# A two-block network on one core: the compressed branch of NSA attention in two halves of the heads, two score steps ahead of the last queries

## The chip, the cores and the metric

The kernel runs on one NeuronCore of a Trainium2 chip, in one launch. The metric is device time in microseconds, the median of three runs. Its engines are TensorE (PE in the profile, PEld its weight loads), VectorE (DVE), ScalarE (ACT), GpSimd (POOL) and SyncE (SP). Each runs its own queue in order; semaphores join them.

## The reference

One sequence of 256 tokens, width 1024, goes through two models, each of two layers: RG-LRU mixer, feed-forward, NSA attention, feed-forward; then feed-forward, S5, feed-forward, feed-forward, MoBA, feed-forward. All arithmetic is float32. The change touches only the NSA mixer. It has 16 heads in 4 groups, key width 96 and value width 64, and three branches:

```python
q = (u[..., :N_HEADS * D_QK] * (D_QK ** -0.5)).reshape(B, S, G, HPG, D_QK)
q_rope = apply_partial_rope(q)
...
s_c = jnp.einsum('tghd,cgd->tghc', qn_t, kc_b).astype(jnp.float32)
mask_c = (c_end[None, :] <= t[:, None])[:, None, None, :]
p_c = masked_softmax(s_c, mask_c)
o_c = jnp.einsum('tghc,cgv->tghv', p_c.astype(vc_b.dtype), vc_b)
...
return g_t[..., 0:1] * o_c + g_t[..., 1:2] * o_s + g_t[..., 2:3] * o_w
```

The compressed branch (`o_c`) attends with the unrotated queries to 15 compressed blocks of keys and values; the selected (`o_s`) and window (`o_w`) branches attend with rotated queries (`q_rope`, the first 24 of 96 dimensions). With 256 tokens both cover all causal keys.

## The kernel before

Weights stream from HBM in units of two "halves". For each half ScalarE makes the high part (`split_hi`, L941) and VectorE the low part (`split_lo`, L1337) four halves ahead of its use; a split into slot `half % 4` waits for `half_used`, so the split of half j + 4 starts only when TensorE has used half j. TensorE multiplies each half in three passes (L2080 to L2082).

In the NSA phase, halves 36 to 51 (numbered within the phase) give the queries: two halves make one unit u of two heads, kept from PSUM by VectorE (`q_s`, L1815), copied by ScalarE (`qr_s`, L1175), and rotated in place by GpSimd (L791 to L807: two small swap DMAs, then three instructions; in-order, the swap of unit u + 1 ahead of the rotation of unit u). Halves 52 on are the output projection.

The attention has 16 steps n: job n // 2 is a pair (group of 4 heads, block b of 128 queries), and the step's parity is the branch, selected or window. Even jobs (b = 0) have 128 keys and one PSUM bank of scores, odd ones 256 keys and two banks. TensorE's order is `scores(0)`, `scores(1)`, then for each n: `scores(n+2)` (L2294, L2297), what `at_step` holds, `outputs(job-1)` on even n (L2452, L2454), `turn(n)` (transposes of the probabilities, L2307). `scores(n)` waits for the exps of step n - 2. VectorE's order is `maxima(n)` (L1675, negation L1677), `factor(n-1)` (L1689, L1691, L1695), then what its `at_step` holds. ScalarE's is `exps(n)` (L1108), `keep(n-1)` (L1119), `at_step`.

The compressed branch of all 16 heads runs inside this: between `scores(1)` and step 0 TensorE makes the rows (`compressed_scores`, L2431), waits for ScalarE's copies of them (`rows_of_scores`, L1179) and turns them (L2437); VectorE does mask, maximum and subtraction at step 1 (L1824 to L1830), ScalarE the exponential (L1183), VectorE sum, gate and product at step 2 (L1834 to L1841), TensorE the transposes at step 2 (L2469), ScalarE the copies (L1188), and `outputs(0)` reads them (L2454).

## Time and profile before

| | |
|---|---|
| median of 3 runs | 1826.48 us (1826.48 to 1829.12) |
| the profiled execution | 1826.14 us, span 1824.2 us |
| mean granted TensorE clock | 0.987 of 2.4 GHz |
| TensorE busy | 96% of the span |
| VectorE, ScalarE, GpSimd busy | 72%, 47%, 22% |
| NSA attention, first scores to last outputs | 484.5 to about 566 us |

Times in rows are counted from the start of the span. A number in brackets is the idle time of the engine just before the instruction, with what ended it. A merged row gives the first start and, for some, the sum of its instructions.

### The profile page before, as it was taken

How to read it: one execution, taken by the hardware profiler on the slowest of the kernel's cores; microseconds unless marked ns; L12 is line 12 of the kernel's file. 1: busy time of each engine (PE TensorE's matmuls, PEld its weight loads, DVE VectorE, ACT ScalarE, POOL GpSimd, SP SyncE). 2: the span in 40 equal slices, each digit the busy share in tenths (PEclk: the TensorE clock that was granted, in tenths of full speed). 3: DMA queues.
4: the chain of work that ended last, by engine and by line, in shares of the span. 5: the costliest groups of instructions: out<-in, count | busy, mean ns of one | idle time of the engine just before them, and what ended most of it. 6: DMA issues, size and time to landing. Idle time of an engine off the chain costs nothing.

```text
span 1824.2 us, 32533 instructions
## 1 busy us (share of the span) xinstructions
PE 1749.9 (96%) x13222; PEld 1656.1 (91%) x13222; DVE 1315.3 (72%) x1663; ACT 863.6 (47%) x1133; POOL 399.8 (22%) x418
## 2 busy tenths in 40 slices
PE   7979999999899999989999989999999999999999
PEld 7969999898888999879998989999899989889998
DVE  7897889888666878788865757666566665666663
ACT  4855444345464544344445235444454435454442
POOL 0223012507803111640013203001200036430000
PEclk9989999999999999999999999999999999999999
DMA  7236567646402667755555434555355645325561
GB/s 314 87 104 213 185 214 259 213 165 223 145 1 76 216 228 270 236 173 187 195 201 205 152 119 149 197 189 210 132 188 183 223 145 179 136 99 184 184 228 49
DMA packets 50235, 321.88 MB, mean 176 GB/s; under 512 B 7473, under 2 KB 8817, under 8 KB 20049
## 3 DMA queue, kind: packets, MB, share of 16 engines
q1 hardware_dynamic: 37584, 286.58, 44.0%
q0 software_dynamic: 11104, 31.72, 5.5%
q10 hardware_dynamic: 1440, 2.10, 0.3%
q8 instruction: 75, 1.23, 0.3%
q14 instruction: 32, 0.25, 0.0%
HBM read 309.16 MB, written 10.09 MB: 175 GB/s over the span
## 4 chain that ended last, share of the span: by engine, by line
PE 81%; DVE 13%; ACT 3%; issue 2%; DMA 1%; POOL 1%; ACTq 0%; DVEq 0%; POOLq 0%
PE bank L2080 17%; PE bank L2081 17%; PE bank L2082 17%; PE bank L2086 14%; PE bank L2087 7%; DVE w_lo L1337 5%; ACT w_hi L941 1%; PE bank L2297 1%; PE bank L2452 1%; DVE hg_lo L1342 1%; DMA b_raw<-in_s_b 1%; PE bank L2307 1%; PE bank L2279 1%; PE bank L2566 1%; PE bank L2280 1%
## 5 line engine op out<-in xcount | busy, mean ns | idle before, releaser
L1337 DVE TENSOR_TENSOR w_lo<-raw,w_hi 128x1024 fp32r<-128x1024 f32 (+2 forms) x516 | 682.5, 1328 | 284.2 <-ACT w_hi L941 282.3
L941 ACT ACTIVATE w_hi<-raw 128x1024 fp32r<-128x1024 f32 (+2 forms) x516 | 563.8, 1096 | 655.3 <-PE bank L2082 407.3
L2080 PE MATMUL bank<-hg_hi,w_hi 128*128 128x256 f32 (+1 forms) x2672 | 766.0, 287 | 35.8 <-DVE hg_lo L1342 21.0
L2081 PE MATMUL bank<-hg_lo,w_hi 128*128 128x256 f32 (+1 forms) x2672 | 759.7, 284 | 0.0
L2082 PE MATMUL bank<-hg_hi,w_lo 128*128 128x256 f32 (+1 forms) x2672 | 759.5, 284 | 0.0
L2080 PEld LDWEIGHTS bank<-hg_hi,w_hi 128*128 128x128 f32 (+1 forms) x2672 | 514.1, 192 | 41.9 <-DVE w_lo L1337 21.9
L2081 PEld LDWEIGHTS bank<-hg_lo,w_hi 128*128 128x128 f32 (+1 forms) x2672 | 514.2, 192 | 0.3
L2082 PEld LDWEIGHTS bank<-hg_hi,w_lo 128*128 128x128 f32 (+1 forms) x2672 | 514.0, 192 | 0.0
L2086 PE MATMUL bank<-hid,w_hi 128*128 128x512 f32 x1056 | 373.1, 397 | 1.6 <-DVE h L1378 1.6
L2087 PE MATMUL bank<-hid,w_lo 128*128 128x256 f32 x1056 | 296.3, 281 | 0.0
L2086 PEld LDWEIGHTS bank<-hid,w_hi 128*128 128x128 f32 x1056 | 198.5, 188 | 50.0 <-DVE h L1378 1.9
L2087 PEld LDWEIGHTS bank<-hid,w_lo 128*128 128x128 f32 x1056 | 200.0, 189 | 0.0
L728 POOL TENSOR_TENSOR sumsq<-h 128x256 f32<-128x256 f32 x9 | 7.5, 830 | 593.4 <-DVE h L1378 593.4
L733 POOL TENSOR_TENSOR square<-h 128x256 f32<-128x256 f32 x63 | 78.0, 1238 | 177.0 <-DVE h L1378 177.0
L736 POOL TENSOR_TENSOR sumsq<-sumsq,square 128x256 f32<-128x256 f32 x63 | 72.5, 1150 | 4.9
L1375 DVE SCALAR_TENSOR_TENSOR h<-bank,h 128x256 f32<-128x256 f32 x80 | 33.5, 419 | 48.1 <-PE bank L2087 47.7
L1005 ACT ACTIVATE silu_s<-gate_s 128x512 f32<-128x512 f32 x66 | 41.1, 623 | 55.5 <-DVE gate_s L1493 55.5
L1009 ACT ACTIVATE hid<-hid_f 128x512 f32 (+1 forms) x66 | 41.8, 634 | 52.6 <-DVE hid_f L1500 52.6
L1497 DVE TENSOR_TENSOR up_s<-bank,rstd 128x512 f32<-128x512 f32 x66 | 45.4, 688 | 22.6 <-PE bank L2082 22.6
L1342 DVE SCALAR_TENSOR_TENSOR hg_lo<-h,vec,hg_hi 128x256 fp32r<-128x256 f32 x72 | 55.8, 783 | 6.2 <-ACT hg_hi L944 6.2
L1493 DVE TENSOR_TENSOR gate_s<-bank,rstd 128x512 f32<-128x512 f32 x66 | 45.4, 688 | 18.4 <-PE bank L2082 18.2
L1500 DVE TENSOR_TENSOR hid_f<-up_s,silu_s 128x512 f32<-128x512 f32 x66 | 45.7, 693 | 6.9
(408 smaller groups left out, 2076.4 us busy)
## 6 DMA issues: line engine op xcount, KB each, us to landing
raw<-in_w SPq DMA_DIRECT2D x186, 1024.0 KB, 4.8
raw<-in_w SPq DMA_DIRECT2D x48, 1408.0 KB, 6.1
raw<-in_q SPq DMA_DIRECT2D x14, 768.0 KB, 4.2
raw<-in_w SPq DMA_DIRECT2D x8, 768.0 KB, 4.1
b_rows<-in_s_b_rows POOLq DMA_DIRECT2D x8, 512.0 KB, 6.9
l_rows<-s_powers POOLq DMA_DIRECT2D x64, 64.0 KB, 8.1
s_ca<-cp_s POOLq DMA_DIRECT2D x8, 512.0 KB, 4.4
s_ba<-ba_s POOLq DMA_DIRECT2D x8, 512.0 KB, 6.6
```

The source lines that it names most:

```text
L733: pool.tensor_tensor(square[:, :], h[:, m, :], h[:, m, :], ALU.mult).then_inc(sq_step, 1)
L736: last = pool.tensor_tensor(sumsq[:, :], sumsq[:, :], square[:, :], ALU.add)
L941: act.activation(w_hi[s][:, 0:n], raw[r][:, c * n:(c + 1) * n], ACT.Copy).then_inc(hi_made, 1)
L1337: dve.tensor_tensor(w_lo[s][:, 0:n], raw[r][:, c * n:(c + 1) * n], w_hi[s][:, 0:n].bitcast(F32), ALU.subtract).then_inc(lo_made, 1)
L1342: dve.scalar_tensor_tensor(hg_lo[:, m, :], h[:, m, :], gain(gain_name, m), hg_hi[:, m, :].bitcast(F32), ALU.mult, ALU.subtract).then_inc(h ...
L1493: dve.tensor_tensor(two(gate_s[:, :]), two(gate[:, :]), twice(rstd), ALU.mult).then_inc(gate_scaled, 1)
L1500: dve.tensor_tensor(hid_f[:, :], up_s[:, :], silu_s[:, :], ALU.mult).then_inc(hidf_made, 1)
L2080: pe.matmul(psum, w_hi_ap, x_hi_ap, start=first, stop=False, **kw)
L2081: pe.matmul(psum, w_hi_ap, x_lo_ap, start=False, stop=False, **kw)
L2082: return pe.matmul(psum, w_lo_ap, x_hi_ap, start=False, stop=last, **kw)
L2086: pe.matmul(psum[:, :].rearrange("p (a t) -> p a t", a=2), w_hi_ap, x_pair, start=first, stop=False)
L2087: return pe.matmul(psum[:, 0:T], w_lo_ap, x_pair[:, 0, :], start=False, stop=last)
```

## The change

The compressed branch is done in two parts, heads 0 to 7 and heads 8 to 15, with half-sized instructions. Part 0's rows come after query half 44, its turning after half 46, VectorE's maxima at half 47 and probabilities at half 49; its last transposes stand between query halves 50 and 51. `scores(0)` and `scores(1)` stand ahead of query half 50. The last two halves are multiplied as the attention's "after scores" part, so ScalarE's and VectorE's splits of half 55, and the keeping and copying of query unit 7, move into steps 0 and 1. Part 1's rows and turning are at TensorE's steps 0 and 1, its maxima at VectorE's step 3, its probabilities at step 5, its transposes at TensorE's step 8. PSUM banks of the query units are exchanged, `kc_s` gets a tile of its own, and the rows of part 1 lie in an unused end of two raw weight tiles.

```diff
-NA_Q_BANKS = (2, 3, 0, 1, 0, 1, 2, 3)
-NA_Q_FREED = {4: 2, 5: 3, 6: 0, 7: 1}
+NA_Q_BANKS = (2, 3, 0, 1, 0, 2, 1, 3)
+NA_Q_FREED = {4: 2, 5: 0, 6: 3, 7: 1}
...
-        kc_s = prob[1][:, 0, 0:NG * 32]
-        sc_rows = prob[2].rearrange("p (e i) t -> p e i t", e=2)
+        kc_s = na.sb("kc_s", [P, NG * 32])
+        sc_rows = [[prob[2][:, i, :] for i in range(2)], [raw[i][:, HALF["w8"] * 2:HALF["w8"] * 2 + T] for i in range(2)]]
...
+                def rows_of_scores(part):
+                    act.wait_ge(sc_rows_done, part + 1)
+                    for i in range(2):
+                        act.activation(sc_rows[part][i], bank[4][:, T * i:T * i + T], ACT.Copy).then_inc(sc_rows_kept, 1)
+
+                def compressed_exps(part):
+                    act.wait_ge(sc_ready, part + 1)
+                    x = score_c[:, :, 8 * part:8 * part + 8, 0:NC]
+                    act.activation(x, x, ACT.Exp).then_inc(sc_exp, 1)
+
+                def compressed_probs(part):
+                    act.wait_ge(pc_turned, part + 1)
+                    act.activation(prob_c[:, :, 2 * part:2 * part + 2, :], bank[6][:, :].rearrange("p (b g q) -> p b g q", b=2, g=2),
+                                   ACT.Copy).then_inc(pc_kept, 1)
+
+                for j in range(51):
                     split_hi(half0 + j + SPLIT)
...
+                        copy_queries((j - 36) // 2)
+                    if j == 45:
+                        rows_of_scores(0)
+                    if j == 48:
+                        compressed_exps(0)
+
+                def first_steps():
+                    split_hi(half0 + 51 + SPLIT)
+                    compressed_probs(0)
+
+                def second_steps():
+                    copy_queries(7)
+                    rows_of_scores(1)
+
+                attention(att, {0: first_steps, 1: second_steps, 4: lambda: compressed_exps(1), 9: lambda: compressed_probs(1)})
...
+                def keep_queries(u):
+                    dve.wait_ge(half_used, half0 + 36 + 2 * u + 2)
...
+                def compressed_maxima(part):
+                    heads = slice(8 * part, 8 * part + 8)
+                    turned_c = bank[(5, 4)[part]]
...
+                    x, top = score_c[:, :, heads, 0:NC], cmp_max[:, :, heads]
+                    own(dve.tensor_reduce(top, x, AX.X, ALU.max))
+                    own(dve.tensor_scalar(top, top, -1e29, None, ALU.max))
+                    dve.tensor_tensor(x, x, top[:, :, :, None].broadcast_to([P, 2, 8, NC]), ALU.subtract).then_inc(sc_ready, 1)
+
+                def compressed_probs(part):
+                    heads = slice(8 * part, 8 * part + 8)
+                    x, den = score_c[:, :, heads, 0:NC], cmp_den[:, :, heads]
+                    dve.wait_ge(sc_exp, part + 1)
+                    own(dve.tensor_reduce(den, x, AX.X, ALU.add))
...
+                    g0 = gates_s[:, :, :].rearrange("p b (h s) -> p b h s", s=3)[:, :, heads, 0]
+                    own(dve.tensor_tensor(den, den, g0, ALU.mult))
+                    dve.tensor_tensor(x, x, den[:, :, :, None].broadcast_to([P, 2, 8, NC]), ALU.mult).then_inc(pc_made, 1)
...
-                attention(Attention("nsa"), {1: compressed_maxima, 2: compressed_probs})
+                        keep_queries((j - 36) // 2)
+                    if j == 47:
+                        compressed_maxima(0)
+                    if j == 49:
+                        compressed_probs(0)
+
+                attention(Attention("nsa"), {0: lambda: split_lo(half0 + 51 + SPLIT), 1: lambda: keep_queries(7),
+                                             3: lambda: compressed_maxima(1), 5: lambda: compressed_probs(1)})
...
+                def compressed_rows(part):
+                    pe.wait_ge(cmp_kept, 5)
+                    pe.wait_ge(proj_read, base + 15 + 4 * part)
+                    for e in range(2):
+                        for a in range(2):
+                            g = 2 * part + a
+                            last = pe.matmul(bank[4][64 * e + 32 * a:64 * e + 32 * a + 32, :].rearrange("p (i t) -> p i t", i=2),
+                                             kc_s[0:96, 32 * g:32 * g + 32], q_s[0:96, 4 * g + 2 * e:4 * g + 2 * e + 2, :], start=True, stop=True)
+                    last.then_inc(sc_rows_done, 1)
+
+                def compressed_turn(part):
+                    pe.wait_ge(sc_rows_kept, 2 * part + 2)
+                    for b in range(2):
+                        for i in range(2):
+                            last = pe.transpose(bank[(5, 4)[part]][:, P * (2 * b + i):P * (2 * b + i) + P], sc_rows[part][i][:, P * b:P * b + P],
+                                                na_tab[:, 3 * T:3 * T + P])
+                    last.then_inc(sc_done, 1)
+
+                def compressed_probs(part):
+                    pe.wait_ge(pc_made, part + 1)
+                    if part:
+                        pe.wait_ge(prob_kept, 12)
+                    for b in range(2):
+                        for a in range(2):
+                            g = 2 * part + a
+                            last = pe.transpose(bank[6][:, P * (2 * b + a):P * (2 * b + a) + P],
+                                                score_c[:, b, 4 * g:4 * g + 4, :].rearrange("p h n -> p (h n)"), na_tab[:, 3 * T:3 * T + P])
+                    last.then_inc(pc_turned, 1)
...
+                for j in range(36, 50):
+                    query_half(j)
+                    if j == 44:
+                        compressed_rows(0)
+                    if j == 46:
+                        compressed_turn(0)
...
-                        for g in range(NG):
-                            last = pe.matmul(bank[5 + e][32 * g:32 * g + 32, :].rearrange("p (i t) -> p i t", i=2), kc_s[0:96, 32 * g:32 * g + 32],
-                                             q_s[0:96, 4 * g + 2 * e:4 * g + 2 * e + 2, :], start=True, stop=True)
-                    last.then_inc(sc_rows_done, 1)
-                    pe.wait_ge(sc_rows_kept, 2)
-                    for b in range(2):
-                        for i in range(4):
-                            last = pe.transpose(bank[(7, 4)[b]][:, P * i:P * i + P], sc_rows[:, i // 2, i % 2, P * b:P * b + P],
-                                                na_tab[:, 3 * T:3 * T + P])
-                    last.then_inc(sc_done, 1)
...
 
                     group = att.step(n)[2]
                     pe.wait_ge(turned, turn_n["nsa"] + 4 + 2 * group + 2)
-                    if n < 2:
+                    if n < 4:
                         pe.wait_ge(mask_kept, 1)
-                        pe.wait_ge(proj_read, base + 16 + 2 * n)
...
-                attention(att, score, pv, step_waits, compressed_scores, {2: compressed_probs})
+                        pe.wait_ge(proj_read, base + 16 + n)
+
+                def last_queries():
+                    query_half(50)
+                    compressed_probs(0)
+                    query_half(51)
+
+                def kept_compressed(part):
+                    pe.wait_ge(pc_kept, part + 1)
+
+                attention(att, score, pv, step_waits, last_queries,
+                          {0: lambda: compressed_rows(1), 1: lambda: compressed_turn(1), 2: lambda: kept_compressed(0),
+                           4: lambda: pe.wait_ge(sc_ready, 2), 8: lambda: compressed_probs(1), 10: lambda: kept_compressed(1)})
```

The other removed lines are the former `compressed_maxima`, `compressed_probs` and `rows_of_scores` for all heads at once, of the same operations.


## Rows read from the trace of the kernel before

**Rows 1.** the page: busy time of each engine, share of the span, instructions.

```profile
PE 1749.9 (96%) x13222; PEld 1656.1 (91%) x13222; DVE 1315.3 (72%) x1663; ACT 863.6 (47%) x1133; POOL 399.8 (22%) x418
```

**Rows 2.** busy us of PE, PEld, DVE, ACT, POOL in two stretches; clock, DMA.

```profile
484.54:512.90 28.36, 21.47 (x138) 17.27 (x137) 22.67 (x40) 16.24 (x54) 14.82 (x14) 0.88 0.20 73
493.00:494.00 1.00, 1.00 (x7) 1.00 (x6) 0.00 (x0) 0.80 (x6) 1.00 (x2) 0.50 0.15 27
```

**Rows 3.** TensorE's timeline behind the queries: start, us, instruction, idle before it.

```profile
484.54 0.39 PE L2294 MATMUL bank<-mask_s 128*128 128x512 f32 x1
...
485.58 0.47 PE L2294 MATMUL bank<-mask_s 128*128 128x512 f32 x1
...
488.11 1.92 PE L2431 MATMUL bank<-q_s,prob 96*32 96x512 f32 x16 [1.16 <-DVE q_s L1815]
492.46 1.67 PE L2437 MATMUL bank<-na_tab,prob 128*128 128x128 f32 x8 [2.44 <-ACT prob L1179]
...
507.42 0.43 PE L2452 MATMUL bank<-prob_t,v_sel 128*64 128x128 f32 x2 [0.69 <-ACT prob_c L1188]
...
509.15 1.09 PE L2307 MATMUL bank<-na_tab,prob 128*128 128x128 f32 x8
...
511.51 1.06 PE L2307 MATMUL bank<-na_tab,prob 128*128 128x128 f32 x8
512.90 0.47 PE L2294 MATMUL bank<-mask_s 128*128 128x512 f32 x1 [0.33 <-ACT prob L1108]
...
515.27 0.65 PE L2452 MATMUL bank<-prob_t,v_sel 128*64 128x128 f32 x4
...
521.90 0.47 PE L2294 MATMUL bank<-mask_s 128*128 128x512 f32 x1
...
523.19 0.43 PE L2452 MATMUL bank<-prob_t,v_sel 128*64 128x128 f32 x2
```

**Rows 4.** ScalarE's timeline beside the queries.

```profile
467.96 0.85 ACT L941 ACTIVATE w_hi<-raw 128x768 fp32r<-128x768 f32 x1 [1.06 <-PE bank L2082]
470.50 0.63 ACT L1175 ACTIVATE qr_s<-q_s 96x512 f32<-96x512 f32 x1 [1.70 <-DVE q_s L1815]
...
479.18 1.06 ACT L941 ACTIVATE w_hi<-raw 128x1024 fp32r<-128x1024 f32 x1 [0.84 <-PE bank L2082]
```

**Rows 5.** the chain that ended last, steps 0 and 2: start, us, what.

```profile
489.93 1.50 ACT prob L1108 x8
...
500.78 1.94 ACT prob L1108 x8
```

**Rows 6.** VectorE's timeline, 463 to 504 us.

```profile
464.82 0.68 DVE L1815 SCALAR_TENSOR_TENSOR q_s<-bank,rstd 96x512 f32<-96x512 f32 x1
...
488.59 1.17 DVE L1677 TENSOR_SCALAR sb_small<-sb_small 128x4 f32<-128x4 f32 x1
...
494.17 0.72 DVE L1824 TENSOR_TENSOR score_c<-bank,na_tab 128x240 f32<-128x240 f32 x2 [1.60 <-PE bank L2437]
...
496.58 1.67 DVE L1830 TENSOR_TENSOR score_c<-score_c,cmp_max 128x480 f32<-128x480 f32 x1
...
501.66 0.65 DVE L1834 TENSOR_REDUCE cmp_den<-score_c 128x32 f32<-128x480 f32 x1
...
503.18 0.66 DVE L1841 TENSOR_TENSOR score_c<-score_c,cmp_den 128x480 f32<-128x480 f32 x1
```

**Rows 7.** GpSimd's timeline, the queries' rotations.

```profile
488.46 1.27 POOL L805 TENSOR_TENSOR raw<-q_s,na_tab 24x512 f32<-24x512 f32 x1
...
491.60 0.54 POOL L791 DMA_DIRECT2D raw<-q_s  x1 [0.55 <-POOL qr_s L807]
```

**Rows 8.** VectorE by line and shape, 436 to 568 us: busy, mean ns | idle.

```profile
L1695 DVE TENSOR_TENSOR prob<-prob,sb_small 128x1024 f32<-128x1024 f32 x8 | 9.8, 1225 | 0.3
L1337 DVE TENSOR_TENSOR w_lo<-raw,w_hi 128x1024 fp32r<-128x1024 f32 x4 | 6.2, 1564 | 3.9 <-ACT w_hi L941 3.9
...
L1677 DVE TENSOR_SCALAR sb_small<-sb_small 128x4 f32<-128x4 f32 x16 | 5.3, 334 | 0.6
```

More of the change, by code:

```diff
@@ L1149, in hi_of_blocks, with copy_queries @@
                     act.activation(dst[:, :, :], src[:, :, :], ACT.Copy).then_inc(blkhi_made, 1)
-                for j in range(52):
+                def copy_queries(u):
+                    act.wait_ge(proj_read, base + 11 + u + 1)
+                    act.activation(qr_s[0:96, 2 * u:2 * u + 2, :], q_s[0:96, 2 * u:2 * u + 2, :], ACT.Copy).then_inc(q_copied, 1)
+                def rows_of_scores(part):
[11 more added lines that the diff above has]
+                for j in range(51):
                     split_hi(half0 + j + SPLIT)
@@ L1740, in nsa_phase @@
                            3: ks_s[0:96, 0:2, :], 4: ks_s[0:96, 2:4, :], 5: kw_s[0:96, 0:2, :], 6: kw_s[0:96, 2:4, :]}
+                def keep_queries(u):
+                    dve.wait_ge(half_used, half0 + 36 + 2 * u + 2)
+                    dve.scalar_tensor_tensor(q_s[0:96, 2 * u:2 * u + 2, :], two(bank[NA_Q_BANKS[u]][0:96, :]), 96.0 ** -0.5,
+                                             rstd[0:96, None, :].broadcast_to([96, 2, T]), ALU.mult, ALU.mult).then_inc(proj_read, 1)
+                def compressed_maxima(part):
+                    heads = slice(8 * part, 8 * part + 8)
+                    turned_c = bank[(5, 4)[part]]
+                    dve.wait_ge(sc_done, part + 1)
+                    dve.wait_ge(pads_zero, 2)
+                    several([dve.tensor_tensor(score_c[:, b, heads, 0:NC].rearrange("p (g e i) n -> p e g i n", g=2, e=2)[:, :, :, i, :],
+                                               turned_c[:, P * (2 * b + i):P * (2 * b + i) + P].rearrange("p (e g n) -> p e g n", e=2, g=2)[:, :, :, 0:NC],
+                                               na_tab[:, NA_CMASK + NC * b:NA_CMASK + NC * b + NC][:, None, None, :].broadcast_to([P, 2, 2, NC]), ALU.add)
+                             for b in range(2) for i in range(2)])
+                    x, top = score_c[:, :, heads, 0:NC], cmp_max[:, :, heads]
+                    own(dve.tensor_reduce(top, x, AX.X, ALU.max))
+                    own(dve.tensor_scalar(top, top, -1e29, None, ALU.max))
+                    dve.tensor_tensor(x, x, top[:, :, :, None].broadcast_to([P, 2, 8, NC]), ALU.subtract).then_inc(sc_ready, 1)
@@ L1742, in nsa_phase @@
                 spills_done(dve, len(PREP_TILES[0]))
                 own(dve.memset(kc_raw[:, :, :], 0.0))
-                for j in range(52):
+                for j in range(51):
                     split_lo(half0 + j + SPLIT)
@@ L2393, in nsa_phase, with query_half @@
                     last.then_inc(half_used, 1)
-                for j in range(36, 52):
+                def compressed_rows(part):
[24 more added lines that the diff above has]
+                    last.then_inc(pc_turned, 1)
+                def query_half(j):
                     u = (j - 36) // 2
```

56 lines of the change are left out of this document (3 added, 53 removed).

## The prediction, made before the change was run

> **What bounds the kernel now.** The first part of the page says that TensorE is busy for 96% of the span, VectorE for 72% and GpSimd for 22% [rows 1]. So a gain can come only from the few stretches in which TensorE stands idle or runs at the lower clock, and I looked for them where the change acts, in the NSA phase. In the query halves TensorE's timeline has no gap. From 484.54 to 512.90, which is from the end of the queries to the scores of step 6, it is busy for 21.47 of 28.36 us, at a granted clock of 0.88; inside it are stretches at 0.50 [rows 2], the lower level, 1.2 GHz. A mean of 0.88 over 28.36 us at two levels of 1 and 0.5 means 6.8 us at the lower one; it came in two stretches, each just behind idle time of TensorE, so one of them costs at most 1.7 us. After 512.90 the steps follow each other nearly without a gap, so whatever has been won or lost there by then stays until the end.
>
> TensorE's timeline names the gaps [rows 3]. After the scores of steps 0 and 1 (1.04 us each, 484.54 to 485.58) it waits 1.16 us for the last `q_s`, works 1.9 us on the compressed rows, waits 2.44 us for ScalarE's copies of them, then transposes. Ahead of the outputs of job 0 it waits 0.69 us for the copied compressed probabilities. In the same stretch VectorE goes through the whole compressed maxima (494.17 to 498.25, 4.1 us) and probabilities (501.66 to 503.84, 2.2 us) [rows 6].
>
> **How I cost the change.** All the same work remains. What moves is its order, on four in-order queues, so I walk through the new order with the durations of before. The comparison point is the start of `scores(6)`, 512.90 us before. Query halves end 2.805 us apart (the ScalarE splits behind halves 45 and 49 start at 467.96 and 479.18, four halves apart [rows 4]); so half 44 is out at 464.90. Eight transposes cost 0.9 us and four 0.45; a two-bank `scores` costs 2.37 (512.90 to 515.27), a one-bank one 1.29 (521.90 to 523.19), `outputs(0)` 1.73 (507.42 to 509.15) [rows 3].
>
> 1. `compressed_rows(0)` stands behind half 44 and needs `keep_queries(3)`, which ends at 465.50 [rows 6]: a new gap of 0.7. Half of the 1.9 us of matmuls brings TensorE to 466.5, and half 46 is out at 472.1.
> 2. `compressed_turn(0)` needs `rows_of_scores(0)`, which stands on ScalarE behind `copy_queries(4)`. That copy ends at 471.13 before [rows 4], hence at 472.7 with the 1.6 us of shift, and two 256-wide copies (I estimate 0.35 each from the 0.63 of a 512-wide one) end at 473.4. A new gap of 1.3, then 0.45: half 49 is out at 482.3.
> 3. Scores 0 and 1 run in front of half 50, which is out at 487.2. `compressed_probs(0)` then needs VectorE to have done, from 477.8: the split of half 51 (1.3), `keep_queries(5)` (0.65), the maxima of half the heads (1.9: the 4.1 us less 1.8 of holds, see below, less a saving of 0.4 in the shorter rows), the splits of 52 and 53 (a 1024-wide one averages 1.56 [rows 8]; the second starts only when ScalarE has done its part at 484.1), `keep_queries(6)` (0.65) and the probabilities of half the heads (1.8). This ends at 488.5: a gap of 1.3, then 0.45, and half 51 is out at 491.75.
> 4. Here the change does not do what it seems to. `maxima(0)` is behind the split of half 54 in VectorE's queue, and ScalarE can make that split only when half 50 is used. So the scores of step 0, done at 483.3, wait until 489.9; maxima (a reduction, 0.65 for this size [rows 6], and a negation) end at 491.2, `exps(0)` (1.50 [rows 5]) at 492.7. `scores(2)` follows with a gap of 1.0 and ends at 495.1.
> 5. `compressed_rows(1)` needs `keep_queries(7)`, and that stands behind the split of half 55, whose ScalarE part (1.06 [rows 4]) stands behind `exps(0)`: 493.7, split 494.95, `maxima(1)` 495.8, `factor(0)` 496.8, keep 497.45. A gap of 2.4, at the place where before 2.44 was lost to ScalarE's copies.
> 6. Rows 0.9, `turn(0)` 0.45, `scores(3)` 2.37, the second turning 0.45, `turn(1)` 0.45: 502.1. ScalarE needs, from the end of `turn(0)`, a keep, a copy, two rows and `exps(2)` (1.94 [rows 5]): 502.75, a gap of 0.65. Then `scores(4)`, `outputs(0)`, `turn(2)`, `scores(5)`: 507.95. The wait of 0.69 ahead of the outputs is gone.
> 7. `turn(3)` needs `factor(3)`, and VectorE has `compressed_maxima(1)` in front of it: `maxima(3)` to 502.85, `factor(2)` (0.35 and 1.22 [rows 8]) 504.4, compressed maxima 506.3, `maxima(4)` 507.15, `factor(3)` 508.7, if nothing holds VectorE.
>
> **The hold.** VectorE's negation of four numbers at 488.59 took 1.17 us and ended at 489.76, when GpSimd's rotation instruction of 488.46 ended (489.73) [rows 6, 7]; the mean over all 16 such negations is 0.33 [rows 8]. The subtraction of 496.58 took 1.67, and the multiplication of the same shape at 503.18 took 0.66, when GpSimd had finished its rotations [rows 6]. The reduction beside them took 0.65. A hold costs between nothing and 1.27 us, the length of GpSimd's instruction. The change moves holds to a bad place: the last swap needs `copy_queries(7)`, so it starts at 500.2 instead of 491.60 [rows 7], and the last two rotations (six instructions of 1.27) run beside step 7, which has six instructions of the exposed kind. Its end is thus between 508.7 and 511.0. The rows do not say which instructions will be caught, so I take the middle, 509.9. `turn(3)` ends at 510.8 and `scores(6)` starts there: 2.1 us earlier than before.
>
> The Trainium skill has the same behaviour as a rule ("SBUF — State Buffer", Who interferes with whom): VectorE and GpSimd share a pair of ports as an exclusive lock, and whoever starts first blocks the other for its whole instruction. By that rule any of the exposed instructions may pay a whole rotation instruction, which is the second rival; the row of 488.59 agrees, and the sum above uses the row.
>
> **Sum.** -2.1 to `scores(6)`; +0.45 for the second half's transposes at step 8, which before were inside the stretch; the compressed probabilities and exps of the second half fall into steps 4, 5 and 9, where VectorE idles and ScalarE waits for `turn`, at no cost (without that cover 2.2). The walk runs at full clock. The gap ahead of `turn(3)` may bring the lower clock: between nothing and 1.2 us (`scores(2)` and `turn(0)` at the lower clock stretched by about that), and I take 0.6. Total -1.05 us. The profiled execution took 1826.14, 0.34 below the median of the runs, so the median goes from 1826.48 to about **1825.5**. Within the forecast case step 7 may move by 1.1 and the clock by 0.6: 1823.8 to 1827.2. A change of 0.2% (3.65 us) is about what this kernel's measurement can tell from none.
>
> **Rivals.**
> - *The cover holds (faster).* VectorE is free of holds in steps 3 to 7: step 7 ends at 508.7, steps 3 to 5 another 0.7 earlier, the clock stays up: -3.5. If moreover the dip behind the attention's last step does not come back, up to 1.7 more: 1821.3. For it: the mean negation of 0.33 shows that most were not held. Against it: the wide splits average 1.56, where a multiplication of as many elements takes 1.22 [rows 8], and by the walk GpSimd rotates up to 493 and again from 501.
> - *GpSimd's holds take over (slower).* Place: the chain of steps 3 to 7, where some 13 exposed instructions follow each other. I have charged 2.9 us; each further hold costs about 0.65. If all ten others are caught it is +6.5, 1832; it ends slower than before by 0.2% from the seventh on. Against it: of 16 negations before, with a mean of 0.33, only a few can have been held [rows 8].
> - *The clock.* The gaps of steps 3, 5 and 7 each bring a stretch at the lower level as the two of before, at up to 1.7 each: -1.65 + 5.1 = +3.5, 1830. Against it: the queries around the gap of step 3 keep TensorE dense.
>
> **Chances.** Forecast case 0.50 (all within 0.2%); cover holds 0.28 (0.19 of it beyond 0.2%); holds 0.12 (0.06 slower beyond 0.2%); clock 0.10 (0.04 beyond). That gives faster 0.19, same 0.71, slower 0.10. The range leaves out about one in ten at each side: 1821.8 to 1829.2.
>
> **What would show it.** In the profile after: gaps of TensorE of about 0.7 and 1.3 us behind halves 44 and 46; `maxima(0)` some 6 us after the scores it reads; a wait on `q_s` ahead of the second compressed rows of 2 to 3 us; the last swap about 8 us later; `scores(6)` 1 to 3 us earlier than 512.9 and nothing changed behind. If `maxima(0)` runs before half 50 ends, step 4 is wrong, and the gain would be several us more. If `factor(3)` ends after 511, step 7 was sized too small. If a difference appears elsewhere, as in the MoBA phase, it is the clock's and not this walk's.

## The result: slower by 0.2%, and the profile after

| | before | after |
|---|---|---|
| median of 20 runs each, us | 1825.41 | 1829.74 |
| lowest to highest, us | 1818.34 to 1829.12 | 1823.64 to 1834.44 |
| profiled execution, us (span) | 1826.14 (1824.2) | 1826.87 (1825.1) |

The ratio after/before is 1.0022, 95% interval 1.0012 to 1.0031. The forecast was 1825.5 with a range to 1829.2: the time is 4.2 us above the one and 0.5 above the other, on the side that had a chance of 0.10. A second set of 11 runs, beside 27 of before, gave 1827.03 against 1824.74, ratio 1.0007 [0.9996, 1.0017]. Runs of one kernel lie up to 11 us apart. The means of the two sets agree better than the medians: they are 3.8 us above before in the first set (1828.92 against 1825.16) and 3.3 in the second (1827.98 against 1824.72). The change gains nothing, and costs some 3.5 us in the mean; in the second set alone the ratio can't be told from one. The forecast also started too high: it took 1826.48 for the kernel before, 1.1 us above the median of 20 runs.

The page after shows the same work as [rows 1]:

```profile
PE 1748.2 (96%) x13222; PEld 1653.7 (91%) x13222; DVE 1315.9 (72%) x1677; ACT 863.5 (47%) x1136; POOL 401.8 (22%) x418
```

What differs is the NSA stretch. I measure it from the start of the fourth `q_s` on VectorE (464.82 before, in [rows 6], and 464.62 after) to the first addition to `h` of the NSA projection (568.80 and 573.42), and call it S: **103.98 us before, 108.80 after, +4.8**. The profiled spans differ by 0.9 only: outside S the clock was at the lower level for 7 us longer in the execution of before (37.7 against 30.7 us, from the mean granted clocks of 0.9868 and 0.9878). I estimate that at 2 to 3 us, from what the two profiles of before show below (1.3 to 1.6 us for 3.4 us). So the spans alone would have hidden the effect.

TensorE's timeline after, from the same place as [rows 3] (start, us, instruction, idle before it and what ended it). These are all the gaps up to the scores of step 6, with the first scores and those of step 6:

```profile
465.44 1.06 PE L2425 MATMUL bank<-q_s,kc_s 96*32 96x512 f32 x8 [0.59 <-DVE q_s L1760]
474.11 0.66 PE L2433 MATMUL bank<-na_tab,prob 128*128 128x128 f32 x4 [1.82 <-ACT prob L1158]
...
484.58 0.39 PE L2319 MATMUL bank<-mask_s 128*128 128x512 f32 x1
...
490.17 0.66 PE L2444 MATMUL bank<-na_tab,score_c 128*128 128x128 f32 x4 [0.37 <-DVE score_c L1788]
...
495.97 0.77 PE L2319 MATMUL bank<-mask_s 128*128 128x512 f32 x1 [2.34 <-ACT prob L1108]
...
500.58 1.06 PE L2425 MATMUL bank<-q_s,kc_s 96*32 96x512 f32 x8 [0.55 <-DVE q_s L1760]
...
505.88 0.47 PE L2319 MATMUL bank<-mask_s 128*128 128x512 f32 x1 [0.57 <-ACT prob L1108]
...
514.95 1.97 PE L2332 MATMUL bank<-na_tab,prob 128*128 128x128 f32 x8 [3.83 <-DVE prob L1711]
516.57 0.78 PE L2319 MATMUL bank<-mask_s 128*128 128x512 f32 x1
```

Every wait that the walk (the seven steps of the prediction) named is there, each with the releaser that it named, and their sum is 10.1 us against 9.3 in the walk. Yet `scores(6)` starts at 516.57 and not at 510.8. The stretch table shows where the rest lies. First before, then after, in two stretches each: to the first scores and to `scores(6)`; then one short stretch of after. The columns are those of [rows 2]: busy us of PE, PEld, DVE, ACT, POOL, granted clock, DMA.

```profile
464.82:484.54 19.72, 19.72 (x172) 19.72 (x170) 11.15 (x11) 8.35 (x11) 17.81 (x16) 1.00 0.53 176
464.82:512.90 48.08, 41.19 (x307) 36.99 (x306) 33.82 (x51) 24.59 (x64) 32.64 (x29) 0.93 0.34 115
```

```profile
464.62:484.58 19.96, 17.56 (x134) 16.29 (x133) 9.26 (x16) 7.82 (x11) 13.73 (x14) 0.91 0.42 148
464.62:516.57 51.95, 41.89 (x303) 37.13 (x301) 34.06 (x62) 23.63 (x64) 33.79 (x29) 0.90 0.30 107
...
475.40:478.80 3.40, 3.40 (x18) 3.40 (x17) 0.38 (x1) 0.00 (x0) 3.32 (x3) 0.51 0.37 149
```

The first of after's two long stretches runs to the first scores, the second to `scores(6)`. Up to `scores(6)` TensorE idles for 10.1 us (51.95 less 41.89), before for 6.9. So of the 3.9 us that after is longer up to there, 3.2 are waits and 0.7 are TensorE's busy time, with 10.4 us at the lower clock against 6.8. The prediction named only 4.3 of before's 6.9: [rows 3] leave out the second longest wait, 1.75 us ahead of the transposes of step 1, behind which the clock of before fell for the second time (0.51 from 503.0 to 506.1):

```profile
501.80 0.66 PE L2307 MATMUL bank<-na_tab,prob 128*128 128x128 f32 x4 [1.75 <-DVE prob L1695]
```

The clock of after is no better than before, 0.90 against 0.93, though the long waits of before are gone: it falls for 3.4 us at 475.4, just behind the gap of 1.82 between the query halves, at 495.9 behind the gap of 2.34, and at 513.0, in the gap of 3.83, for 6.8 us. In S that makes 13.6 us at the lower level, 1.2 GHz, against 10.2 before. The queries, which before had a clock of 1.00, now have 0.91.

The long last wait is made on VectorE. Its timeline in steps 0 to 4, and below it GpSimd's:

```profile
490.99 2.14 DVE L1353 TENSOR_TENSOR w_lo<-raw,w_hi 128x1024 fp32r<-128x1024 f32 x1 [0.88 <-ACT w_hi L941]
493.05 0.68 DVE L1691 TENSOR_REDUCE sb_small<-bank 128x4 f32<-128x512 f32 x1
...
496.81 1.23 DVE L1353 TENSOR_TENSOR w_lo<-raw,w_hi 128x1024 fp32r<-128x1024 f32 x1 [2.52 <-ACT w_hi L941]
...
506.16 1.10 DVE L1707 TENSOR_TENSOR sb_small<-sb_small,gates_s 128x4 f32<-128x4 f32 x1
507.30 1.22 DVE L1711 TENSOR_TENSOR prob<-prob,sb_small 128x1024 f32<-128x1024 f32 x1
...
509.72 1.44 DVE L1775 TENSOR_TENSOR score_c<-score_c,cmp_max 128x240 f32<-128x240 f32 x1
...
511.79 0.51 DVE L1693 TENSOR_SCALAR sb_small<-sb_small 128x4 f32<-128x4 f32 x1
...
512.42 1.22 DVE L1707 TENSOR_TENSOR sb_small<-sb_small,gates_s 128x4 f32<-128x4 f32 x1
```

```profile
503.68 0.55 POOL L791 DMA_DIRECT2D raw<-q_s  x1 [8.08 <-ACT qr_s L1153]
...
505.96 1.28 POOL L805 TENSOR_TENSOR raw<-q_s,na_tab 24x512 f32<-24x512 f32 x1
507.32 2.33 POOL L807 TENSOR_TENSOR qr_s<-raw,raw 24x512 f32<-24x512 f32 x1
509.62 1.27 POOL L802 TENSOR_TENSOR raw<-raw,na_tab 24x512 f32<-24x512 f32 x1
510.86 1.42 POOL L805 TENSOR_TENSOR raw<-q_s,na_tab 24x512 f32<-24x512 f32 x1
512.35 1.25 POOL L807 TENSOR_TENSOR qr_s<-raw,raw 24x512 f32<-24x512 f32 x1
```

A multiplication of four numbers a row that takes 0.16 to 0.17 us when GpSimd is idle takes 1.10 and ends at 507.26, where GpSimd's instruction of 505.96 ends (507.24). The one of 512.42 ends at 513.64, GpSimd's of 512.35 at 513.60. With the 1.44 (0.41 without GpSimd) and the 0.51 (0.17) this is 3.4 us of holds in front of one `factor(3)`. The reductions and reciprocals between them took no longer than elsewhere (0.68 at 511.08, 0.17 at 512.22). The last swap starts at 503.68, where before it was 491.60 [rows 7].

### The profile page after: what moved, and what is told of

It reads as the page before. It is cut to its first block, busy times and chain, and to the rows that moved or that the text cites. A ratio compares the mean times of both kernels' runs of the same rounds, so it can differ in the third digit from the quotient of the medians.

```text
span 1825.1 us, 32556 instructions
## 1 busy us (share of the span) xinstructions
PE 1748.2 (96%) x13222; PEld 1653.7 (91%) x13222; DVE 1315.9 (72%) x1677; ACT 863.5 (47%) x1136; POOL 401.8 (22%) x418
## 4 chain that ended last, share of the span: by engine, by line
PE 80%; DVE 13%; ACT 3%; issue 1%; DMA 1%; POOL 1%; ACTq 0%; DVEq 0%; POOLq 0%
PE bank L2105 17%; PE bank L2106 17%; PE bank L2107 17%; PE bank L2111 14%; PE bank L2112 7%; DVE w_lo L1353 5%; ACT w_hi L941 1%; PE bank L2322 1%; PE bank L2498 1%; DVE hg_lo L1358 1%; PE bank L2332 1%; DMA l_rows<-s_powers 1%; PE bank L2304 1%; PE bank L2613 1%; PE bank L2305 1%
```

## The experiments

Each kernel is timed beside runs of before on the same chip; S is from its profile, and "low" is the time within S at which the clock was granted at the lower level.

| kernel | S, us | low, us | median (before), us | ratio [95%] |
|---|---|---|---|---|
| before_again | 105.06 | 13.6 | 1824.86 (1824.74) | 1.0000 [0.9988, 1.0013] |
| changed_again | 106.92 | 6.8 | 1827.03 (1824.74) | 1.0007 [0.9996, 1.0017] |
| no_query_gaps | 104.17 | 6.8 | 1826.15 (1825.46) | 1.0005 [0.9993, 1.0018] |
| maxima_first | 104.34 | 6.8 | 1827.06 (1825.46) | 1.0009 [0.9999, 1.0019] |
| late_part_1 | 107.54 | 13.6 | 1828.63 (1825.46) | 1.0011 [0.9998, 1.0024] |
| scores_behind | 112.38 | 13.6 | 1831.57 (1825.46) | 1.0035 [1.0023, 1.0048] |
| gaps_filled | 105.71 | 3.4 | 1826.93 (1823.98) | 1.0014 [1.0005, 1.0023] |
| rotate_late | 109.72 | 13.6 | 1829.36 (1823.98) | 1.0037 [1.0023, 1.0050] |
| scores_only | 103.94 | 13.6 | 1826.15 (1823.98) | 1.0007 [0.9997, 1.0017] |
| three_moves | 100.05 | 3.4 | 1822.74 (1823.98) | 0.9996 [0.9985, 1.0007] |
| splits_out | 98.54 | 3.4 | 1820.36 (1824.74) | **0.9963 [0.9950, 0.9977]** |
| splits_out_behind | 103.56 | 6.8 | 1826.71 (1824.74) | 1.0011 [1.0000, 1.0022] |

**no_query_gaps** puts the compressed rows and their turning each one query half later, behind halves 45 and 47:

```diff
-                    if j == 44:
+                    if j == 45:
                         compressed_rows(0)
-                    if j == 46:
+                    if j == 47:
                         compressed_turn(0)
```

> The first half's rows stand behind query half 45 and its turning behind half 47, so TensorE should not wait inside the queries. Theory A (the change loses by the gaps it opens in the queries, 0.59 and 1.82 us in the profile after, and by the lower clock granted just behind the second one, 1.7 us at most): 2 to 4 us less than the changed kernel, no stretch at 1.2 GHz between 466 and 485 us. Rival B (the loss is all in the attention's first steps, where VectorE is the late one): VectorE's order is unchanged there, so what is won in the queries is waited for again ahead of the scores of step 2; less than 1 us.

Both gaps and the fall of the clock behind them are gone, and S is 104.17, 4.6 less than after (2.7 less than changed_again). The gaps that are left are 0.67 ahead of the transposes of the compressed probabilities, 1.15 ahead of `scores(2)`, 2.18 ahead of the second compressed rows, and 1.98 and 2.08 ahead of `turn(2)` and `turn(3)`. Beside changed_again, which has as much low clock in S, what went is mainly the 2.4 us of waits. The mean of its runs is 1.4 us above before, where the changed kernel's are 3.8 and 3.3 above. So these 2.4 us of waits in dense matmuls are the larger part of what the change costs, and with them out the kernel cannot be told from before.

**maxima_first** takes the splits of halves 54 and 55 from in front of `maxima(0)` in the queues of ScalarE and VectorE: that of 54 goes to step 1 (ScalarE's part to the end of step 0), that of 55 to step 2.

```diff
-                attention(Attention("nsa"), {0: lambda: split_lo(half0 + 51 + SPLIT), 1: lambda: keep_queries(7),
+                def second_steps():
+                    keep_queries(7)
+                    split_lo(half0 + 50 + SPLIT)
+
+                attention(Attention("nsa"), {1: second_steps, 2: lambda: split_lo(half0 + 51 + SPLIT),
                                              3: lambda: compressed_maxima(1), 5: lambda: compressed_probs(1)})
```

> VectorE and ScalarE make the splits of halves 54 and 55 behind the maxima and exps of steps 0 and 1 instead of ahead of them. Theory B (splits in front of the first maxima are what makes TensorE wait 2.34 us ahead of the scores of step 2, and the keeping of the last query unit late): the first maxima move from 493.05 to about 490.5, the gap of 2.34 us shrinks below 0.5, the lower clock at 496 us goes; 3 to 5 us less than the changed kernel. Theory A: this leaves the gaps in the queries, and the maxima of step 3 still come late; under 1.5 us.

TensorE's gaps behind the queries:

```profile
498.84 0.47 PE L2323 MATMUL bank<-mask_s 128*128 128x512 f32 x1 [0.58 <-ACT prob L1108]
...
506.28 1.97 PE L2336 MATMUL bank<-na_tab,prob 128*128 128x128 f32 x8 [4.35 <-DVE prob L1711]
```

The gap of 2.34 ahead of `scores(2)` and the one ahead of the second compressed rows are gone, as step 4 of the walk says they must be. But a wait of 4.35 stands ahead of `turn(2)`, and the clock falls in it (0.51 from 504.6 to 511.4): VectorE now waits in step 2 for the split that was put there. The wait has moved with the split, and little is gained: 3 to 5 us were expected of theory B, and the ratio of 1.0009 lies between the two sets of the changed kernel.

**late_part_1** moves VectorE's `compressed_maxima(1)` from step 3 to 4 and `compressed_probs(1)` from 5 to 6, out of the way of `factor(3)`:

```diff
-                                             3: lambda: compressed_maxima(1), 5: lambda: compressed_probs(1)})
+                                             4: lambda: compressed_maxima(1), 6: lambda: compressed_probs(1)})
```

> The second half's maxima move from VectorE's step 3 to step 4 and its probabilities from step 5 to step 6, behind the factor that the transposes of step 3 wait for. Theory C (the second half's maxima in front of that factor make the gap of 3.83 us and the two stretches of lower clock behind it, 513 to 520 us): the gap shrinks by the 2.6 us that the four compressed instructions took, and one lower stretch at least goes; 3 to 5 us less than the changed kernel. Rival (GpSimd's rotations hold VectorE there whatever it does): the gap stays over 2.5 us, under 1.5 us gained.

The gap of 3.83 becomes two, 1.59 ahead of `turn(2)` and 1.54 ahead of `turn(3)`: together 0.7 less. S is 107.54, between the two profiles of the changed kernel. The compressed maxima are out of the way, but GpSimd now holds the wide multiplication of `factor(2)` (2.25 us at 509.78, where it takes 1.22 alone) and three small instructions. So the rival, GpSimd's holds, fits better than theory C.

**scores_behind** puts the first two steps' scores back behind the last query half and leaves the rest as changed:

```diff
+                if att.nsa:
+                    after_scores()
                 scores(0)
                 scores(1)
-                if after_scores:
+                if after_scores and not att.nsa:
                     after_scores()
```

> The scores of steps 0 and 1 go back behind the last query half; all else as changed. If running them early is worth anything, TensorE's 2.1 us of scores now lie behind half 51 and the first maxima, at 493.05 in the changed kernel, wait for them until about 494.3: 1 to 2 us more than the changed kernel. If they are worth nothing, because the first maxima are held by a split anyway, the time is the same within 0.5 us.

S grows to 112.38. The scores had been the cover of the compressed probabilities, whose transposes now wait for 3.47 instead of 0.37. Against after, each beside its own runs of before, the ratio rises from 1.0022 to 1.0035, some 2.4 us (5.1 from the 1.0007 of the second set).

**gaps_filled** is the changed kernel with matmuls whose result nobody reads (256 columns, constant tiles) in the waits: three ahead of the first turning, four behind query half 51, eight ahead of `turn(3)`. What is computed stays the same, and no wait is taken away. Each such matmul is two records in the trace.

```diff
+                    if att.nsa and n == 3:
+                        pe.wait_ge(prob_kept, kept_at(att, n))
+                        for _ in range(8):
+                            pe.matmul(bank[6][:, 0:T], ones_d[:, :], sumsq[:, :], start=True, stop=True)
...
                 def compressed_turn(part):
+                    if part == 0:
+                        fill(bank[7], 3)
                     pe.wait_ge(sc_rows_kept, 2 * part + 2)
...
                     query_half(51)
+                    fill(bank[7], 4)
```

> The changed kernel with idle TensorE time filled by matmuls that nobody reads: three products of 256 columns in front of the wait of 1.82 us in the queries, four in front of the 2.34 us ahead of the scores of step 2, eight inside the 3.83 us ahead of the transposes of step 3. No wait is shortened and no order changed; the results are the same. Theory D (the lower clock behind these gaps, not only the gaps, makes the loss): none of the stretches at 1.2 GHz at 475, 496 and 513 us is there, 3 to 6 us less than the changed kernel. Rival (the gaps alone are the loss, and other engines set the pace at either clock): within 1 us of the changed kernel, or slower by what does not fit.

TensorE's timeline, first the fill and the waits, then the stretch table:

```profile
471.66 1.46 PE L2435 MATMUL bank<-sumsq,ones_d 128*128 128x256 f32 x6
473.63 0.66 PE L2443 MATMUL bank<-na_tab,prob 128*128 128x128 f32 x4 [0.52 <-ACT prob L1158]
...
489.00 0.66 PE L2454 MATMUL bank<-na_tab,score_c 128*128 128x128 f32 x4 [1.23 <-DVE score_c L1788]
...
497.76 1.06 PE L2429 MATMUL bank<-q_s,kc_s 96*32 96x512 f32 x8 [1.36 <-DVE q_s L1760]
...
503.06 0.47 PE L2319 MATMUL bank<-mask_s 128*128 128x512 f32 x1 [0.58 <-ACT prob L1108]
...
508.35 3.72 PE L2330 MATMUL bank<-sumsq,ones_d 128*128 128x256 f32 x16
512.13 1.09 PE L2336 MATMUL bank<-na_tab,prob 128*128 128x128 f32 x8
512.98 0.47 PE L2319 MATMUL bank<-mask_s 128*128 128x512 f32 x1
```

```profile
464.14:482.56 18.42, 17.31 (x142) 15.77 (x141) 9.31 (x16) 6.98 (x11) 12.94 (x14) 1.00 0.42 140
464.14:512.98 48.84, 44.44 (x333) 39.04 (x332) 33.31 (x60) 23.55 (x64) 33.45 (x29) 1.00 0.33 114
```

The clock stays at 1.00 up to `scores(6)`, and that stretch is 48.84 us where after has 51.95, with 10.4 us at the lower level in it: **3.1 us are the clock's**, in these two profiles. The second profile of the changed kernel has 50.02 us there with 3.4 us at the lower level, so only 1.2 us are the clock's in that one. In the means over all runs filling gained about 1 us: 2.6 above before, where the changed kernel is 3.8 and 3.3 above. The expectation of 3 to 6 us was too high. The 11 runs lie within 2.9 us (1824.87 to 1827.77), where the 20 of the changed kernel spread over 10.8 and the 11 of its second set over 9.4; the long runs are gone and the shortest is no shorter. It is still 0.14% slower than before, so the clock is not the whole cost, and by the means it is the smaller part. And it shows the walk without the clock: `turn(3)` starts at 512.13 although nothing else is late.

**rotate_late** makes GpSimd's last swap and the last two rotations wait until TensorE has turned the probabilities of step 4, so that nothing holds VectorE in steps 2 to 4:

```diff
+                    if late and i == 7:
+                        pool.wait_ge(prob_turned, sub_n["nsa"] + 5)
```

> The last swap and the last two rotations on GpSimd wait for the transposes of step 4, so they no longer run beside VectorE's steps 2 to 4. Theory E (GpSimd's instructions hold VectorE there: five of its rows in the profile after are 0.35 to 1.1 us longer than their like, 3.3 us together): the gap of 3.83 us ahead of the transposes of step 3 shrinks by about 2.5 us, and one lower stretch may go; 2.5 to 4 us less than the changed kernel. Rival (VectorE is late there by its own work, the maxima of the second half): under 1 us.

```profile
512.90 1.09 PE L2334 MATMUL bank<-na_tab,prob 128*128 128x128 f32 x8 [1.20 <-DVE prob L1713]
...
527.98 1.09 PE L2334 MATMUL bank<-na_tab,prob 128*128 128x128 f32 x8 [2.14 <-DVE prob L1713]
...
531.72 1.97 PE L2334 MATMUL bank<-na_tab,prob 128*128 128x128 f32 x8 [0.68 <-DVE prob L1713]
```

The wait of 3.83 ahead of `turn(3)` is 1.20, and none of VectorE's instructions on four numbers a row there takes longer than 0.18 (the reductions aside), so 2.6 us were the holds' share at that place; 2.14 and 0.68 come back ahead of `turn(6)` and `turn(7)`, beside which GpSimd now rotates. S is 109.72 and the ratio 1.0037. The holds are real, but the six GpSimd instructions have to run somewhere, and at neither of the two places tried has VectorE's chain room for them.

**scores_only** is the kernel before with the scores of steps 0 and 1 ahead of query half 50 and the exchanged banks, the compressed branch in one piece behind the queries:

```diff
-                for j in range(36, 52):
+                for j in range(36, 50):
+                    query_half(j)
...
+                    query_half(50)
+                    query_half(51)
...
-                    if n < 2:
+                    if n < 4:
...
-                        pe.wait_ge(proj_read, base + 16 + 2 * n)
+                        pe.wait_ge(proj_read, base + 16 + n)
```

> The kernel before with one part of the change alone: banks exchanged and the scores of steps 0 and 1 ahead of query half 50, the compressed branch in one piece as before. VectorE does its splits in its loop up to half 55 and keeps the last queries before the first maxima, so the maxima of step 0 come at the same time as before. If the early scores by themselves help: the compressed rows can start when the last queries are kept, with no scores behind them; TensorE's order gains nothing and the gap behind half 51 grows by the 2.1 us of scores that filled it. The same as before within 0.5 us, or up to 2 us slower through the clock.

S is 103.94, as before. The wait for the last `q_s` grows from 1.16 to 4.07:

```profile
491.33 3.64 PE L2436 MATMUL bank<-q_s,prob 96*32 96x512 f32 x16 [4.07 <-DVE q_s L1815]
```

Early scores alone bring nothing: the scores no longer cover the wait for `keep_queries(7)`.

**three_moves** joins no_query_gaps, maxima_first and late_part_1.

> No gaps in the queries, the maxima of steps 0 and 1 ahead of the splits of halves 54 and 55, and the second half's maxima and probabilities one step later on VectorE: the three edits together. By theories A, B and C the gaps left are those that VectorE needs at step 3, under 2 us; from 3 to 7 us less than the kernel before. If the three shift the same wait from one place to the next, about the kernel before, within 1 us.

S is 100.05, 3.9 below before, while the ratio of 0.9996 can't be told from one. The largest wait left is 4.34 us ahead of `turn(2)`. VectorE's timeline shows the split of half 55 standing in step 2 ahead of what `turn(2)` needs, and behind it a negation held by GpSimd (1.14 instead of 0.17):

```profile
498.11 1.23 DVE L1353 TENSOR_TENSOR w_lo<-raw,w_hi 128x1024 fp32r<-128x1024 f32 x1 [3.21 <-ACT w_hi L941]
...
500.57 1.14 DVE L1693 TENSOR_SCALAR sb_small<-sb_small 128x4 f32<-128x4 f32 x1
```

**splits_out** moves that one split, on VectorE alone, from step 2 to step 7:

```diff
-                attention(Attention("nsa"), {1: second_steps, 2: lambda: split_lo(half0 + 51 + SPLIT),
+                attention(Attention("nsa"), {1: second_steps, 7: lambda: split_lo(half0 + 51 + SPLIT),
```

> As three_moves, but VectorE's split of half 55 stands at step 7 instead of step 2, where it waited 3.21 us for ScalarE's part. Theory F (what is late at every one of the changed kernel's gaps is VectorE, and each time a split or a compressed part stands in front of the maxima or the factor that TensorE waits for): the gap of 4.34 us ahead of the transposes of step 2 falls under 1 us, the low clock at 505 us goes; 2.5 to 4 us less than three_moves, 4 to 7 less than the kernel before. Rival (GpSimd's last rotations hold VectorE in that place): the gap stays over 2 us.

```profile
504.25 1.09 PE L2336 MATMUL bank<-na_tab,prob 128*128 128x128 f32 x8 [2.12 <-DVE prob L1711]
...
520.63 1.09 PE L2336 MATMUL bank<-na_tab,prob 128*128 128x128 f32 x8 [1.30 <-DVE prob L1711]
```

```profile
501.95 2.25 DVE L1711 TENSOR_TENSOR prob<-prob,sb_small 128x1024 f32<-128x1024 f32 x1
```

The wait ahead of `turn(2)` is gone (it starts at 499.91 without one), as theory F says. A wait of 2.12 now stands ahead of `turn(3)`, where GpSimd holds VectorE's multiplication (2.25, alone 1.22): the rival had the mechanism, at the next step. And the split costs 1.30 ahead of `turn(7)`, beside which it now stands. S is 98.54, and the median of 5 runs is 4.4 us below before: ratio 0.9963 [0.9950, 0.9977]. All its runs (1817.74 to 1820.71) are below the median of before. This order beats both kernels, though with five runs only; it is a different one from the change, with the same instructions.

**splits_out_behind** is splits_out with the edit of scores_behind, the first scores behind the last query half, to see what the early scores are worth once the rest is in order:

> splits_out with the scores of steps 0 and 1 back behind the last query half. Theory: here, with VectorE free, the early scores cover the maxima and exps of step 0, so putting them back costs 2 to 4 us against splits_out. If early scores are worth nothing, the same within 1 us.

S is 103.56, 5.0 more, and the median 1826.71, 6.4 more, with a wait of 2.91 ahead of the transposes of the compressed probabilities. So the early scores, worth 2.4 us or more in the changed kernel and nothing by themselves in scores_only, are worth the most in the version in which least else is late.

**changed_again** and **before_again** are the two kernels once more, unchanged, to see how far one profile can be trusted.

> The changed kernel once more, for a second profile and more times. The waits are the same within 0.1 us, since they follow from the order; the stretches of lower clock lie elsewhere or are of another number, if they depend on how the gaps fall in time. Median 1828 to 1831.

> The kernel before once more, for a second profile. The same waits within 0.1 us; from the last kept unit 3 to the first added tile 104 us, up to 2 us more or less by where the lower clock falls. Median 1824 to 1827.

TensorE's waits in the second profile of the changed kernel:

```profile
489.26 0.66 PE L2444 MATMUL bank<-na_tab,score_c 128*128 128x128 f32 x4 [1.25 <-DVE score_c L1788]
...
493.40 0.47 PE L2319 MATMUL bank<-mask_s 128*128 128x512 f32 x1 [0.67 <-ACT prob L1108]
...
498.01 1.50 PE L2425 MATMUL bank<-q_s,kc_s 96*32 96x512 f32 x8 [2.18 <-DVE q_s L1760]
...
509.26 1.09 PE L2332 MATMUL bank<-na_tab,prob 128*128 128x128 f32 x8 [1.98 <-DVE prob L1711]
...
513.56 1.09 PE L2332 MATMUL bank<-na_tab,prob 128*128 128x128 f32 x8 [2.08 <-DVE prob L1711]
```

I had expected the same waits to within 0.1. The places are the same, the sizes are not: 0.67 where 2.34 was, 2.18 where 0.55 was, 1.98 and 2.08 instead of one 3.83. In this execution the clock did not fall in the queries, so they ended 1.6 us earlier, counted from the start of S (482.80), and VectorE's instructions lay otherwise beside GpSimd's; that this is the reason is likely but not shown. The sum of the waits, 10.6 against 10.1, stays nearly the same. For the kernel before the waits came back within 0.05, and only the clock differed. That gives a price: up to `scores(6)` 6.8 us more at the lower level made 2.6 us (50.71 against 48.08), and behind it 3.4 us less made 1.6 (54.35 against 55.90).

## Why the prediction was wrong

It forecast a gain where there was a loss, and two of its terms failed: the clock, which the walk took as full but for 0.6 us, and GpSimd's holds. It forecast S shorter by about 1 us and it became 4.8 longer, a miss of 5.9, made of 1.0 in steps 1 to 6, 1.9 in step 7, 2.5 in the clock (3.1 less the 0.6 charged) and 0.5 behind. These are shares of one profile. The comparison with gaps_filled splits it, with starts counted from the `q_s` that opens S and set beside the walk's:

| | walk | gaps_filled | after |
|---|---|---|---|
| first scores (step 2) | 17.5 | 18.4 | 20.0 |
| compressed rows of part 1 (step 5) | 32.6 | 33.6 | 36.0 |
| `turn(3)` (step 7) | 45.1 | 48.0 | 50.3 |
| `scores(6)` | 46.0 | 48.8 | 52.0 |

- *Steps 1 to 6: right in order and place, 1.0 us too short.* With the clock up, the whole walk to the second rows and to `scores(4)` (503.06, that is 38.9 from the start, against 37.9) is off by 1.0, nearly all of it from step 2, where the turning started 0.9 late. The walk moved `copy_queries(4)` by the 1.6 us of shift, but VectorE's `q_s` ahead of it started at 472.18 and not at 471.4, since the split of half 49 in front of it now started behind a GpSimd instruction and took 1.79 where it had taken 1.03 before. So this is a hold too, and one that the prediction did not look for in the queries. The row of before, then of after on VectorE and GpSimd:

```profile
468.83 1.03 DVE L1337 TENSOR_TENSOR w_lo<-raw,w_hi 128x768 fp32r<-128x768 f32 x1 [0.94 <-ACT w_hi L941]
```

```profile
470.46 1.79 DVE L1353 TENSOR_TENSOR w_lo<-raw,w_hi 128x768 fp32r<-128x768 f32 x1 [2.78 <-ACT w_hi L941]
```

```profile
470.15 1.28 POOL L807 TENSOR_TENSOR qr_s<-raw,raw 24x512 f32<-24x512 f32 x1
```

The gaps of steps 3 to 5 came out as 0.37, 2.34 and 0.55 in place of 1.3, 1.0 and 2.4; in the second profile as 1.25, 0.67 and 2.18, which is nearly the walk. Where the wait lands differs between the executions, what they add up to (3.3 and 4.1 against 4.7) much less. Step 4's claim that `maxima(0)` stands behind the split of half 54 is shown by maxima_first and by the rows (484.81 + 1.05 for the scores, 493.05 for their maxima).
- *Step 7: too short by 1.9.* `factor(3)` had bounds of 508.7 and 511.0, and the middle was taken. Against the same start it came 2.9 late in gaps_filled, 1.9 more than was inherited, and so beyond the bound: 3.4 us of holds where the middle charged 1.15 and the upper end 2.3. Four instructions were held, three of them for 0.9 to 1.05 us of GpSimd's 1.3. The walk had the crowding right (the last swap late, six rotations beside the step) and then took the middle of its bounds, as if half the holds would be missed; even its upper end, 2.3, was too low. The same four were held in gaps_filled (1.11, 1.43, 0.51 and 1.22). The Trainium skill ("SBUF — State Buffer", Who interferes with whom) says that the one that starts first blocks the other for its whole instruction; the rows of 506.16 and 512.42 agree, ending 0.02 and 0.04 us behind GpSimd's.
- *The clock: the largest term, 3.1 where 0.6 was charged.* The walk ran at full clock, which counted the 3.4 us that the two falls of before had cost as won, and gave back 0.6 for one gap. It looked for the clock only at the last gap. The rival "clock" named the gaps of steps 3, 5 and 7, argued that dense matmuls protect the one of step 3, which lies between query halves, and did not name that of step 2. In the trace the clock fell 1.3 us behind the gap of step 2, the 1.82, and then dense matmuls run at half speed, 3.4 us of them; the other falls came at steps 4 and 7. So the rival had the mechanism but one place of three, and that its 1830 lies beside the measured 1829.74 is luck: it priced a fall at 1.7 us, where the two profiles of before give 1.3 to 1.6, and left out the holds, which gave 1.9 of the miss in step 7 and most of the 1.0 ahead of it. Its chance of 0.10 was too low.
- *The miss is not the slowdown.* The clock is the largest term of the miss because the walk booked the 3.4 us of before's falls as won and they were not. Between the kernels it differs little: the mean granted clock is 0.9865 over the 31 runs of the changed kernel and 0.9870 over the 89 of before for which it is on record. In the 20 runs of after, 0.001 of mean clock goes with 1.2 us (1823.64 at 0.990, 1834.44 at 0.981), so I estimate the 0.0005 at 0.6 us of the 3.3 to 3.8 us between the means. The rest is mostly waits, 3.2 us up to `scores(6)` in the first profile.
- *Behind `scores(6)`* 0.5 more than thought: 56.85 against 55.90 + 0.45.
- *The size of what can be told.* The 0.2% came from three runs of before, 2.6 us apart. With 20 runs the lowest and highest are 10.8 apart, and the effect itself is 0.2%.

What stays open: why the same gap brings the clock down in one execution and not in another. The profile of changed_again has less low clock in S than that of before (6.8 against 10.2) and is still 2.9 us longer, by its waits. And filling the gaps gave 3.1 us between two profiles but could not be told from the changed kernel in the ratios (1.0014 against 1.0022 and 1.0007). Waits of 10.1 and 10.6 against 6.9 us are in the profiles; the falls of the clock behind them are not always. The two sets of the changed kernel, 1.0022 and 1.0007 in the ratio, are closer in their means (3.8 and 3.3 us above before) than in their medians.

## What to carry to other kernels

A latency chain that is moved in between dense matmuls must be late enough that none of its steps is waited for: one query half later the same move opened no gap there, where it had cost two waits of 0.59 and 1.82 us and, in one of two profiles, a fall of the clock. Before moving a step, read on each in-order queue what stands in front of its producer; here a weight split that nobody needs before the projection, some 75 us later, stood ahead of the first maxima. Putting the splits behind the chain, with the compressed steps later too, turned a loss of 0.1 to 0.2% into a gain of 0.4%; without the last of these moves, VectorE's split of half 55, the kernel (three_moves) can't be told from before. Do not book a fall of the clock as won because the wait ahead of it goes, and price the clock with each new gap, not only with the longest. Where VectorE's multiplications, subtractions and negations follow each other beside a stream of GpSimd instructions, charge at least every second one a whole hold: four of eight were held in front of `factor(3)` here, while reductions and reciprocals were not.

## What the hardware showed that was not expected

- The clock falls behind gaps that are short: 1.82 us in after (a clock of 0.51 from 475.40 to 478.80), but in changed_again the same gap, 1.82 at 473.88, did not bring it down. In the 20 runs of after the shortest, 1823.6 us, has a mean clock of 0.990, and the longest, 1834.4 us, one of 0.981.
- Three unread matmuls in a gap (1.46 us of busy time) left a wait of 0.52 there, and the clock stayed at 1.00 through the queries; with the other two fills it stayed up to `scores(6)`, 48.84 us, which neither profile of the changed kernel shows.
- The holds go both ways: GpSimd's rotation instruction, 1.25 to 1.28 us alone, took 2.33 at 507.32 when VectorE's wide multiplication (507.30 to 508.52) was beside it.
